# Route's temporaries in the activations' place, two expert pairs asked for in the route, and activations fetched back beside the last experts

### What does this kernel compute?

```python
lg = xt @ w_group                       # 4 groups, the best one taken
le_g = (xt @ w_expert)[..., of that group, 8 experts]
e_top, e_loc = lax.top_k(le_g, 2)
w = g_w[:, None] * softmax(e_top)
def expert_block(e, toks):              # blocks of rows of one expert
    gate, up = split(xt[toks] @ w_gate_up[e], 2)
    return (silu(gate) * up) @ w_down[e]
out = zeros.at[row_tok].add(yb * row_w)
x = layer_norm(alpha * x + out) * g + b
```

### Which lines change?

The route's temporaries go to the front of the arena, where x lay (x is not read there after the mixer). That frees the fourth place of the ring, and both pair 2 and pair 3 are asked for in the route, pair 3 after the logits have been read. The order of the ring's places changes. Behind the last pair's weights, SyncE's queue fetches x back (and, one pair later, the norm's two rows) into places whose pairs are done; `combine` no longer does. In layer 0 the first K/V weights are asked for when the third tile's rows have been gathered. In layer 1's mixer end, the last tile of x is stored by GpSimd's queue instead of SyncE's, as it is in layer 0 before and after.

```diff
@@ Norm @@
+        self.out = x
...
-        v.tensor_tensor(x[0:n, i, :], x[0:n, i, :], self.gb[0:n, 1, :], ALU.add).then_inc(self.shifted, 1)
+        v.tensor_tensor(self.out[0:n, i, :], x[0:n, i, :], self.gb[0:n, 1, :], ALU.add).then_inc(self.shifted, 1)
...
-SLOTS = [(1, 2, 0, 3), (0, 1, 2, 3)]
+SLOTS = [(1, 2, 3, 0), (0, 1, 3, 2)]
+BACK_OFF, ROWS_OFF = (34560, 22528), (40512, 28224)
...
@@ route @@
-        at = [XT_OFF]
+        at = [0]
...
-                if lgt_off >= W_OFF:
-                    sp.wait_ge(logit, 1)
-                weights.load_gate_up(sp, 2, 2)
-                weights.load_down(sp, 2, 2)
+                for j in (2, 3):
+                    if j == 3:
+                        sp.wait_ge(logit, 1)
+                    weights.load_gate_up(sp, j, j)
+                    weights.load_down(sp, j, j)
...
+class Back:
+    def __init__(self, nc, A, R, layer):
+        self.A, self.layer = A, layer
+        self.x, self.gb = R(BACK_OFF[layer], NT, D), R(ROWS_OFF[layer], 2, D)
...
+    def load_x(self, eng, x_dram):
+        for i, (t0, n) in enumerate(TILES):
+            eng.dma_start(self.x[0:n, i, :], x_dram[t0:t0 + n, :]).then_inc(self.x_in[i], 16)
+
+    def load_rows(self, eng):
+        for c, name in enumerate(("ln_g", "ln_b")):
+            eng.dma_start(self.gb[:, c, :], self.A[name][self.layer, 1].partition_broadcast(P)).then_inc(self.gb_in, 16)
...
@@ experts @@
-                sp.wait_ge(x_in, 16)
-                weights.load_gate_up(sp, RING - 1, RING - 1)
-                weights.load_down(sp, RING - 1, RING - 1)
                 for j in range(RING, NPAIR):
                     sp.wait_ge(gu_done, j - RING + 1)
                     weights.load_gate_up(sp, j, j % RING)
                     sp.wait_ge(dn_done, j - RING + 1)
                     weights.load_down(sp, j, j % RING)
+                sp.wait_ge(dn_done, NPAIR - 3)
+                back.load_x(sp, x_dram)
+                sp.wait_ge(dn_done, NPAIR - 2)
+                back.load_rows(sp)
...
@@ combine @@
-                for i, (t0, n) in enumerate(TILES):
-                    sp.dma_start(x[0:n, i, :], x_dram[t0:t0 + n, :]).then_inc(x_in[i], 16)
-                    if i == 1:
-                        norm.load_rows(sp)
                 if next_in is not None:
+                    sp.wait_ge(y_in[2], 32)
                     next_in(sp)
...
@@ attention_out @@
-                n_st = norm.store(sp, lambda i, t0, n: [x_dram[t0:t0 + n, :]])
+                n_st = norm.store(sp, lambda i, t0, n: [x_dram[t0:t0 + n, :]], range(4))
                 sp.wait_ge(full, NJ)
                 weights.load_gate_up(sp, 1, 1)
                 weights.load_down(sp, 1, 1)
                 sp.wait_ge(norm.stored, n_st)
+
+            @block.gpsimd
+            def _(pool):
+                i = norm.order[NT - 1]
+                t0, n = TILES[i]
+                pool.wait_ge(norm.shifted, NT)
+                pool.dma_start(x_dram[t0:t0 + n, :], x[0:n, i, :]).then_inc(last_stored, 16)
+                pool.wait_ge(last_stored, 16)
```

More of the change, by code:

```diff
@@ L756, in store @@
             for dst in dsts(i, t0, n):
-                eng.dma_start(dst, self.x[0:n, i, :]).then_inc(self.stored, 16)
+                eng.dma_start(dst, self.out[0:n, i, :]).then_inc(self.stored, 16)
                 n_st += 1
@@ L805, in turn @@
             for k in range(4):
-                ins = pe.transpose(self.turn_bank[h][:, P * k:P * k + n], self.x[0:n, i, P * (4 * h + k):P * (4 * h + k) + P], self.ident[0:n, 0:n])
+                ins = pe.transpose(self.turn_bank[h][:, P * k:P * k + n], self.out[0:n, i, P * (4 * h + k):P * (4 * h + k) + P], self.ident[0:n, 0:n])
             ins.then_inc(self.full, 1)
@@ L1049 @@
 SLOT_OFF = [W_OFF, W_OFF + 2 * W_SIZE, W_OFF + 4 * W_SIZE, W_OFF - 2 * W_SIZE]
-SLOTS = [(1, 2, 0, 3), (0, 1, 2, 3)]
+SLOTS = [(1, 2, 3, 0), (0, 1, 3, 2)]
+BACK_OFF, ROWS_OFF = (34560, 22528), (40512, 28224)
 MOE_FREE = FREE + 128
-LGT_OFF = MOE_FREE
+LGT_OFF = 20480
 LGT1_OFF = 46720
@@ L1069, in place @@
             n += n % 2
-            if at[0] < FREE and at[0] + n > FREE:
-                at[0] = MOE_FREE + TOK
             at[0] += n
             return R(at[0] - n, *shape, dt=dt, np_=np_)
[L1075 to L1078, removed]
+        le, le2, keye, ie = (place(NT, NE) for _ in range(4))
+        oh, both, rank = place(2, NT, NE), place(NT, NE), place(NT, NE)
+        assert at[0] == NT * 2 * P
+        in_row = R(0, NT, 2, P)
+        pos, sel, over = (place(NT, NE) for _ in range(3))
+        cmpb = R(at[0] - 3 * NT * NE, NMORE, NE)
+        place(NMORE * NE - 3 * NT * NE)
+        lg, ig, keyg, ohg, ex = (place(NT, NG) for _ in range(5))
+        ib, i64, bef = place(NMORE), place(NE), place(NMORE)
         top = place(3, NT)
         low, gsum, gw, dif, ed, inv = (place(NT) for _ in range(6))
-        ex = place(NT, NG)
-        both = place(NT, NE)
         tri, ones = place(P), place(P)
         total, nblk, pend, base, one32 = (place(NE) for _ in range(5))
-        rank, pos, sel, over = place(NT, NE), place(NT, NE), place(NT, NE), place(NT, NE)
         dstf = place(NT, 2)
-        cmpb, bef = place(NMORE, NE), place(NMORE)
         NCOL = (NROW + P - 1) // P
@@ L1090, in route @@
         rem, remf, quo = place(NT, 2, dt=I32), place(NT, 2), place(NT, 2)
-        in_row, in_col = place(NT, 2, P), place(NT, 2, NCOL)
+        in_col = place(NT, 2, NCOL)
         lgT = R(lgt_off, TOK, np_=NG + NE)
-        assert at[0] <= W_OFF
+        assert at[0] <= min(SLOT_OFF)
         bank = s.banks(3)
@@ L1274, in load_router, with experts @@
         sp.dma_start(router[:, :, NG:], A["moe_w_expert"][layer].rearrange("(k p) n -> p k n", p=P)).then_inc(self.router_in, 16)
-def experts(nc, R, T, name, ident, weights, x_dram, y_rows):
+class Back:
+    def __init__(self, nc, A, R, layer):
+        self.A, self.layer = A, layer
+        self.x, self.gb = R(BACK_OFF[layer], NT, D), R(ROWS_OFF[layer], 2, D)
+        *self.x_in, self.gb_in = self.signals = Scope.handles(nc, [f"back{layer}_x{i}_in" for i in range(NT)] + [f"back{layer}_gb_in"])
+    def load_x(self, eng, x_dram):
[4 more added lines that the diff above has]
+            eng.dma_start(self.gb[:, c, :], self.A[name][self.layer, 1].partition_broadcast(P)).then_inc(self.gb_in, 16)
+def experts(nc, R, T, name, ident, weights, back, x_dram, y_rows):
     with Scope(nc, name) as s:
@@ L1560, in _, with combine @@
                 if_more(act, None, body)
-def combine(nc, A, R, T, name, layer, ident, x, x_dram, y_rows, outs=None, next_in=None):
+def combine(nc, A, R, T, name, layer, ident, out, back, y_rows, outs=None, next_in=None):
     with Scope(nc, name) as s:
         dst, wt = T(DST_OFF, NT, 2, dt=I32), T(WT_OFF, 2, NT)
-        x_in = [s.sem(f"x_in{i}") for i in range(NT)]
+        x, x_in = back.x, back.x_in
         yg = R(MOE_FREE, NT, 2, D)
@@ L1571, in combine @@
         bank = s.banks()
-        norm = Norm(nc, A, R, s, layer, 1, ident, x, R(XT_OFF, KT, TOK), GB_OFF, bank[0:2], None, None)
-        assert norm.end <= MOE_FREE
+        norm = Norm(nc, A, R, s, layer, 1, ident, x, R(XT_OFF, KT, TOK), ROWS_OFF[layer], bank[0:2], None, None)
+        norm.gb_in, norm.out = back.gb_in, out
         with nc.Block() as block:
@@ L3287, in attention_out @@
         low, lowered = R(47424, 512, np_=64), s.sem("lowered")
+        last_stored = s.sem("last_stored")
         full, used, low_read, w_high, w_split, o_high, o_split = (
@@ L3475, in build @@
             recycle(nc, weights.signals)
+            back = Back(nc, A, R, layer)
             route(nc, R, T, f"route{layer}", ident, weights, (LGT_OFF, LGT1_OFF)[layer])
-            experts(nc, R, T, f"moe{layer}", ident, weights, x_dram, y_rows)
+            experts(nc, R, T, f"moe{layer}", ident, weights, back, x_dram, y_rows)
             more_experts(nc, A, R, T, f"more{layer}", layer, ident, weights, x_dram, y_rows)
-            recycle(nc)
+            recycle(nc, back.signals)
             kv_in = Scope.handles(nc, [f"kv_weights{layer}_in"])[0]
-            combine(nc, A, R, T, f"comb{layer}", layer, ident, x, x_dram, y_rows, next_in=first_kv_weights(A, R, kv_in) if layer == 0 else None,
+            combine(nc, A, R, T, f"comb{layer}", layer, ident, x if layer == 0 else back.x, back, y_rows, next_in=first_kv_weights(A, R, kv_in) if layer == 0 else None,
                     outs=(O["y_prompt"], O["y_sample"]) if layer == 1 else None)
```

### What did one profiled run look like?

How to read it: one execution, slowest core, us unless ns; L and a number is a source line. 1 busy time by engine, 2 the same in 40 slices (tenths; PEclk the granted TensorE clock), 3 DMA queues, 4 the chain that set the end, 5 groups by cost and what they waited for, 6 DMA issues and landing times. The chain is left out here.

```text
span 2646.5 us, 34083 instructions
## 1 busy us (share of the span) xinstructions
PE 2208.0 (83%) x12473; PEld 1524.4 (58%) x12473; DVE 1328.3 (50%) x2481; ACT 1136.0 (43%) x2224; POOL 212.1 (8%) x279
## 2 busy tenths in 40 slices
PE   4899998999988879948884697698899998768970
PEld 3677776888876756733331487544366665633320
DVE  4766656666646974431111622467645565521115
ACT  5687877777752314310001422156455555200102
POOL 1011110111100000000001000000022220000001
PEclk9999999999988779959997798779899999879985
DMA  7744534444431733089997632100097774379994
GB/s 241 272 189 184 211 156 183 199 195 198 194 106 45 96 113 130 17 342 423 424 426 299 241 102 82 37 1 1 1 352 268 286 262 176 150 326 425 425 393 167
DMA packets 111000, 551.70 MB, mean 208 GB/s; under 512 B 35632, under 2 KB 43824, under 8 KB 75888
## 3 DMA queue, kind: packets, MB, share of 16 engines
q1 hardware_dynamic: 74736, 298.53, 30.0%
q0 software_dynamic: 25808, 228.08, 22.1%
q10 hardware_dynamic: 10320, 23.26, 2.4%
HBM read 506.93 MB, written 46.97 MB: 209 GB/s over the span
## 5 line engine op out<-in xcount | busy, mean ns | idle before, releaser
L1901 ACT COPY cc_rows<-cc_bank 64x512 f32<-64x512 f32 x512 | 297.6, 581 | 167.9 <-PE cc_bank L1806 134.1
L1869 PE MATMUL cc_bank<-cc_hi,cc_w_hi 128*128 128x512 f32 x768 | 330.6, 431 | 3.5 <-ACT cc_hid L1919 3.5
L1869 PE MATMUL cc_bank<-cc_hi,cc_w_lo 128*128 128x512 f32 x768 | 305.4, 398 | 0.0
L1355 PE MATMUL moe_bank<-arena 128*64 128x512 f32 x1024 | 243.0, 629 | 25.7 <-DMA arena<-in_moe_w_gate_up 22.8
L1806 PE MATMUL cc_bank<-all_ident,cc_raw 128*128 128x128 f32 x1024 | 158.3, 279 | 48.3 <-DMA cc_raw<-in_cache_cmp_kv,cc_idx 27.9
L1355 PEld LDWEIGHTS moe_bank<-arena 128*64 128x64 f32 x1024 | 85.8, 145 | 177.6 <-issue 147.2
L1806 PEld LDWEIGHTS cc_bank<-all_ident,cc_raw 128*128 128x128 f32 x1024 | 128.4, 143 | 88.4 <-issue 58.4
L1869 PEld LDWEIGHTS cc_bank<-cc_hi,cc_w_lo 128*128 128x128 f32 x768 | 145.8, 190 | 34.5
L1869 PEld LDWEIGHTS cc_bank<-cc_hi,cc_w_hi 128*128 128x128 f32 x768 | 146.8, 191 | 30.4 <-issue 10.0
L1869 PE MATMUL cc_bank<-cc_lo_b,cc_w_hi 128*128 128x512 f32 x384 | 151.4, 394 | 0.0
L1869 PE MATMUL cc_bank<-cc_lo_a,cc_w_hi 128*128 128x512 f32 x384 | 151.2, 394 | 0.0
(11 more groups left out here) (497 smaller groups left out, 4422.8 us busy)
## 6 DMA issues: line engine op xcount, KB each, us to landing
arena<-in_moe_w_gate_up SPq DMA_DIRECT2D x64, 2048.0 KB, 27.9
arena<-in_moe_w_down SPq DMA_DIRECT2D x64, 1024.0 KB, 30.6
y_rows<-arena ACTq DMA_DIRECT2D x32, 512.0 KB, 9.7
arena<-in_cache_win_kv SPq DMA_DIRECT2D x8, 1024.0 KB
out_s_win<-in_cache_win_kv SPq DMA_DIRECT2D x8, 1008.0 KB
arena<-in_kv_w SPq DMA_DIRECT2D x3, 2048.0 KB, 13.8
y_rows<-cc_hid SPq DMA_DIRECT2D x1, 4352.0 KB, 48.0
arena<-in_b_w_qg SPq DMA_DIRECT2D x1, 4288.0 KB, 24.0
```

Of the source, the lines that this page charges most:

```text
L1355: ins = pe.matmul(BG[q][r, :], xgT[:, k, r], weights.gate_up[j % RING][e][:, k, :], start=(k == 0), stop=(k == KT - 1))
L1869: ins = pe.matmul(BM[n][:, :], w[:, var, sp_, P * m:P * m + P], (lo[r] if x is lo else x[:, r])[:, var, :, :], start=(sp_ == 0 and i == 0) ...
L1901: ins = nc.scalar.copy(dst, src)
```

### How long did it take before?

| what | before |
|---|---|
| median of three runs | 2646.32 us (2645.62 to 2646.79) |
| profiled execution, its own time | 2648.25 us |
| its span | 2646.5 us |
| granted TensorE clock, mean | 0.903 |
| PE, DVE, ACT, POOL busy | 83%, 50%, 43%, 8% |
| experts of layer 0, first gate-and-up product to last down product | 1187.6 to 1425.8 us |
| experts of layer 1, the same | 2347.1 to 2585.4 us |
| DMA share and rate, 1250 to 1300 us | 1.01, 426 GB/s |
| DMA share and rate, 1178 to 1180 us (between route and experts, layer 0) | 0.00, 0 GB/s |
| DMA share and rate, 2330 to 2340 us (the same, layer 1) | 0.01, 2 GB/s |
| combine of layer 1, first gather issued to the end | 2592.2 to 2646.5 us |

### Faster or slower?

The kernel now needs 0.52% less time.

The changed kernel takes 2632.54 us (median of six, 2631.47 to 2639.09) beside 2646.55 us (2645.62 to 2650.08) of the kernel before: ratio 0.9948, 95% interval 0.9937 to 0.9958, 14.0 us less. Measured a second time, later and beside other runs of the first kernel, it took 2635.82 us beside 2644.83 us: ratio 0.9965 (0.9951 to 0.9978), 9.0 us less. So the two medians put the gain at 14 and 9 us.

What follows compares the result with a forecast made beforehand. Both expert stages were taken as bound by transfers, with DMA engines full at 426 GB/s. Combine's 15 us saved, less 4.5 and 2 us lost in layers 0 and 1, gave about 8 us: 2638.5 us, 8 in 10 between 2630 and 2646.

Steps and rivals of the forecast that it cites:

- Combine's front: Start of combine, both layers: moving 3.4 MB of fetches to the queue's idle tail saves 7 us in layer 1, nearly 8 in layer 0.
- The rival, gathers bound by their own issue: Combine's gathers hardly speed up at 1.24 us issue each; with full 8 and 5 us losses, 2652 us; slower given 0.07.
- Asking for the fourth pair in the route: Layer 0 and 1 experts: early request brings layer 0's fifth pair forward about 2 us only; layer 1 gains 1 to 2.
- the first gather beside the fourth pair's bytes: Layer 0, route to experts: gather nears 12.0 us, first products and fifth pair some 7 us later, 3 to 5 us lost.
- the slower store and the earlier fourth pair: Layer 1: store takes 9.3 us instead of about 3, early pair gives 1 to 2; 1 to 3 us lost, net.
- The forecast's terms, 15 less 4.5 and 2: Whole kernel: 15 us saved in combine, 4.5 lost in layer 0, 2 in layer 1, about 8 us saved.

### Why was the prediction right, and which terms were off?

The kernel was forecast 8 us faster, at 2638.5 us with a range of 2630 to 2646, and took 2632.5 us, 14.0 us less than before; a second measurement gave 9.0 us less. The main cause of the gain is that combine no longer fetches activations and norm rows beside its gathers. With only that part kept (the fetches beside the last experts, into their new places), the kernel took 2632.2 us beside 2644.8 us, where the whole change took 2635.8 us; with only that part undone, it took 2652.3 us beside 2647.2 us, slower than the kernel before.

- **Combine's front was said to be bound by 3.4 MB of fetches beside the gathers, worth 7 and 8 us.** Right in cause and nearly in size: from combine's first gather to its end 43.3 us in place of 51.0 in layer 1, 45.2 in place of 53.5 in layer 0, 16.1 us in all against 15. In layer 0 the first K/V weights moved away from the gathers as well; no run shows that part by itself. They landed in time: the first product behind combine waits 3.4 us for VectorE, as before. The chain on VectorE starts 12.6 us after the first gather's issue (20.3 before, 13 forecast), and its pace of 6.64 us per tile is unchanged. The rival, gathers bound by their own issue, falls: they are still issued 1.24 us apart, and the first weighting comes 6.5 us after the first issue in place of 11.4, the second 9.8 in place of 17.5. The fetches fit behind the last weights, with one small price, counted below with the experts: in layer 1 the last store of results holds combine up for 7.6 us after its issue in place of 6.0.
- **Asking for the fourth pair in the route was said to bring little, since the ring is full until the first products end.** Right. In layer 0 the gap between route and experts was filled, but one of the same kind opened behind it: the DMA share is 0.42, 0.27 and 0.29 from 1192 to 1204 us, where before it was 1.00 or above. In layer 1 the fourth pair moved ahead of the first gather, and the engines wait behind it: 0.06, 0.36, 0.18, 0.30 and 0.00 in windows of 4 us from 2332 to 2352. (In the kernel before, the fourth pair of layer 0 was said to be in by 1200.8; with the second gather beside it, its last transfer landed at 1204.3.) With the request alone put back to its old place, the experts took 253.4 and 253.3 us in place of 255.7 and 250.4: one layer loses what the other gains.
- **In layer 0 the first gather beside the fourth pair's bytes was said to land 7 us later and to cost 3 to 5 us.** Right in sign; the 4.5 us of the sum were too much. It lands 5.2 us later (9.8 us after its issue, 4.6 before), and the experts take 2.6 us more (3.2 from the second profile of each kernel). The step that was off is the gather's time, put at the 12.0 us that the gathers beside flowing weights took in the kernel before. The forecast had it issued at 1180.7, which is the end of its issue; the issue starts at 1179.58, and its 4.6 us are counted from there.
- **In layer 1 the slower store and the earlier fourth pair were said to cost 1 to 3 us net.** Right: 1.3 us. The last store lands 9.6 us after its issue (3.0 before), which costs 4.1 us and not the 6 of its landing (the route starts 33.2 us behind the first full tile's store, 29.2 before), and the experts gain 2.8 us where 1 to 2 were forecast. Behind the first gather's issue the last pair's products begin 229.3 us later in place of 231.9, they take 7.1 us in place of 8.8, as TensorE's clock stayed at its upper level through a wait for weights of 1.1 us and not 2.3, and the slower last store gives 1.5 us back.
- **The sum.** The forecast's terms, 15 less 4.5 and 2, are 8.5 us and were rounded to 8. As measured they give 12.2 us (11.3 from the second profile of each kernel), 4 us more than forecast: 1 from combine, 2 from layer 0, 1 from layer 1, all on one side. For the other 2 us up to the first measured 14.0 no cause was found in the change: between the two first profiles 3 us lay in stretches it doesn't touch, the attention took 785 to 792 us in the profiles of eight executions, and the second measurement fell 3 us on the other side of the 12.2. That the second measurement's 9.0 us lie within 1 us of the forecast 8 is luck: scatter went one way, and terms that were too small the other.

Why the request helps layer 1 and not layer 0 is shown by a kernel in which only layer 1's last store of activations is back on SyncE's queue, ahead of the second pair's weights. Then the second pair is asked for 7.5 us ahead of the route in place of 18.1, the fourth pair is still flowing when the gather is issued, the gather takes 8.1 us in place of 4.6, and the experts take 256.1 us in place of 250.4. With store and request both as before, they take 252.7 us. In these runs the early request pays only where its bytes are in before the small transfer that everything waits for. The best of the kernels by its stages is the one with combine's part alone, 16.6 us less than the first kernel; the store on GpSimd's queue and the early request take 4 to 5 us of that back.

### What carries over to other kernels?

Filling an idle stretch of the DMA engines gains nothing if the next request hangs on work that starts behind that stretch: follow the ring's release (first gather, first products, fifth request) before counting the gap as won. Large transfers ahead of a small one that heads the chain doubled its time here, so fetch them early enough to be done, or after it; large ones into the idle tail of the queue, as here activations behind the last weights, cost at most 1.5 us where they had taken some 8 us at the front of the next stage. And compare stages cut at two instructions, not only totals: here totals and the long attention scattered by several us, the five stages around the change by less than 1.

### What did the runs show of the hardware that was not expected?

A single 512 KB gather, alone on the engines, landed 4.6 us after its issue; issued while weights asked for some 30 us earlier were still flowing, it took 8.1 us in one case and 9.8 to 10.1 us in the others, though 512 KB at 426 GB/s are 1.2 us. In layer 0 of the changed kernel it landed 2 to 3 us ahead of the end of those weights (the DMA share is 1.02, 0.89 and 0.14 from 1191 to 1194, the gather landed at 1190.6). With layer 1's last store back on SyncE's queue gather and weights ended together (0.98, 0.55, 0.09 and 0.00 from 2338 to 2342, the gather landed at 2341.4).

TensorE's clock at the last pair of experts. Windows of 2 us (length, busy time of PE, PEld, DVE, ACT and POOL, the granted clock, DMA share, GB/s) of the kernel before, the first two in layer 0, the last two in layer 1:

```profile
1412.00:1414.00 2.00, 2.00 (x6) 0.47 (x4) 0.00 (x0) 0.00 (x0) 0.00 (x0) 0.50 0.98 410
1414.00:1416.00 2.00, 2.00 (x10) 0.66 (x8) 0.00 (x0) 0.00 (x0) 0.00 (x0) 0.85 0.88 369
...
2570.00:2572.00 2.00, 1.03 (x4) 0.34 (x6) 0.00 (x0) 0.00 (x0) 0.00 (x0) 0.93 1.00 410
2572.00:2574.00 2.00, 2.00 (x8) 0.73 (x6) 0.00 (x0) 0.00 (x0) 0.00 (x0) 0.50 0.99 412
```

And of the changed kernel in layer 1:

```profile
2562.00:2564.00 2.00, 0.91 (x6) 0.24 (x6) 0.69 (x1) 0.59 (x1) 0.00 (x0) 1.00 1.00 410
2564.00:2566.00 2.00, 2.00 (x12) 0.68 (x10) 0.00 (x0) 0.00 (x0) 0.00 (x0) 1.00 1.03 422
```

In layer 0 of the kernel before the last pair's products begin at 1411.6, after a wait of 2.8 us for weights, and the clock is at 0.50 (1.2 GHz) in the window from 1412. In its layer 1, after a wait of 2.3 us, they begin at 2571.0, and the clock is at 0.50 in the window from 2572. It stays at 1.00 (2.4 GHz) in the changed kernel's layer 1, where the wait was 1.1 us. The same 32 products, a timeline row of the kernel before (layer 1):

```profile
2570.97 8.78 PE L1355 MATMUL moe_bank<-arena 128*64 128x512 f32 x32 [2.29 <-DMA arena<-in_moe_w_gate_up]
```

And two of the changed kernel, one from each layer:

```profile
1414.17 9.44 PE L1375 MATMUL moe_bank<-arena 128*64 128x512 f32 x32 [4.37 <-DMA arena<-in_moe_w_gate_up]
...
2563.48 7.09 PE L1375 MATMUL moe_bank<-arena 128*64 128x512 f32 x32 [1.09 <-DMA arena<-in_moe_w_gate_up]
```

So here weights that came 1.2 us later cost 1.7 us more than their delay (2.29 and 1.09 us of wait in layer 1), and the longest of these waits, 4.4 us, went with products 2.4 us longer than the shortest.
